# Reordering the front of a two-layer trunk whose long second part gathers expert rows

**Profiler page.** The page is one execution under the profiler, slowest core; times in us unless marked ns, Lnnn a source line. Parts: engine busy times, 40 slices in busy tenths (PEclk is TensorE's granted clock), DMA queues, the critical chain, the costliest instruction groups (busy, mean ns, idle before and its releaser), DMA issues.

```text
span 1692.2 us, 19596 instructions
## 1 busy us (share of the span) xinstructions
PE 1176.9 (70%) x6696; PEld 483.0 (29%) x6696; DVE 1057.1 (62%) x2444; ACT 475.1 (28%) x1499; POOL 609.5 (36%) x548
## 2 busy tenths in 40 slices
PE   6986686767757677677757688776676766655565
PEld 2545331222313224333213256322222211100100
DVE  2553667665455575666676674676467777777744
ACT  1302533222223232222233321232233322332221
POOL 0000334544223434334344432344344544444441
PEclk8998787779868868877878799987787766677766
DMA  9754989999999999999999999999999999999995
GB/s 383 284 196 142 395 315 422 421 421 421 421 421 421 420 421 420 420 418 420 421 421 421 417 420 418 410 394 422 422 421 421 421 422 420 419 421 421 422 420 231
DMA packets 92856, 667.87 MB, mean 395 GB/s; under 512 B 10428, under 2 KB 10940, under 8 KB 11860
## 3 DMA queue, kind: packets, MB, share of 16 engines
q0 software_dynamic: 73728, 536.90, 76.7%
q1 hardware_dynamic: 19028, 129.71, 19.1%
HBM read 665.52 MB, written 1.05 MB: 394 GB/s over the span
## 4 chain that ended last, share of the span: by engine, by line
DMA 39%; PE 32%; DVE 15%; issue 6%; ACT 5%; POOL 1%; ACTq 0%; DVEq 0%; POOLq 0%; SPq 0%
DMA t_ring<-in_uv,t_ids 36%; PE p_t L783 6%; PE p_a L838 5%; DVE t_ring L1268 5%; PE p_b L838 4%; PE p_a L765 3%; PE p_b L649 2%; PE p_a L649 2%; ACT L1022 1%; PE p_b L765 1%; DMA t_wring<-in_w_conv 1%; POOL t_ring L552 1%; ACT t_wt L1028 1%; PE p_t L821 1%; PE p_a L746 1%
## 5 line engine op out<-in xcount | busy, mean ns | idle before, releaser
L552 POOL DMA_INDIRECT t_ring<-in_uv,t_ids x512 | 573.4, 1120 | 1054.1 <-PE p_a L838 473.1
L1268 DVE CUSTOM_DVE_ANT_0 t_ring<-t_ring,t_hrep 128x1024 f32<-128x1024 f32 x512 | 629.6, 1247 | 436.5 <-DMA t_ring<-in_uv,t_ids 274.5
L838 PE MATMUL p_b<-t_ring,t_wt 128*32 128x512 f32 x1024 | 347.7, 847 | 236.1 <-ACT t_wt L1028 234.2
L838 PE MATMUL p_a<-t_ring,t_wt 128*32 128x512 f32 x1024 | 318.7, 767 | 219.6 <-ACT t_wt L1028 218.6
L1022 ACT ACTIVATE t_gel<-t_dots 128x1 f32<-128x1 f32 x512 | 102.7, 201 | 637.0 <-DVE t_dots L1268 629.0
L1028 ACT ACTIVATE t_wt<-t_wg,t_gel 128x32 f32<-128x32 f32 x512 | 164.5, 321 | 104.9 <-PE p_a L838 34.7
L838 PEld LDWEIGHTS p_b<-t_ring,t_wt 128*32 128x32 f32 x1024 | 42.5, 125 | 483.4 <-ACT t_wt L1028 479.8
L838 PEld LDWEIGHTS p_a<-t_ring,t_wt 128*32 128x32 f32 x1024 | 41.8, 120 | 402.1 <-ACT t_wt L1028 386.3
L783 PE MATMUL p_t<-t_hT,t_wring 128*128 128x128 f32 (+1 forms) x768 | 126.1, 326 | 3.5 <-ACT t_hT L905 2.3
L783 PEld LDWEIGHTS p_t<-t_hT,t_wring 128*128 128x128 f32 x768 | 113.4, 203 | 31.7 <-issue 23.3
L1022 ACT ACT_TABLE_LOAD x35 | 44.9, 1283 | 55.0 <-DVE t_dots L1268 54.8
(11 more groups left out here) (170 smaller groups left out, 1032.8 us busy)
## 6 DMA issues: line engine op xcount, KB each, us to landing
t_wring<-in_ada SPq DMA_DIRECT2D x48, 1024.0 KB, 9.5
t_wring<-in_w_q SPq DMA_DIRECT2D x24, 1024.0 KB, 10.7
t_wring<-in_w_conv SPq DMA_DIRECT2D x24, 1024.0 KB, 11.0
t_wring<-in_w_out SPq DMA_DIRECT2D x16, 1024.0 KB, 8.8
t_ring<-in_uv,t_ids POOLq DMA_INDIRECT x512, 18.1
t_hrep<-in_w_in SPq DMA_DIRECT2D x4, 1024.0 KB, 11.5
t_ring<-in_w_in SPq DMA_DIRECT2D x4, 1024.0 KB, 23.1
t_x<-in_x SPq DMA_DIRECT2D x1, 1024.0 KB, 7.5
```

The lines of the kernel that those rows point to most:

```text
L552: nc.gpsimd.indirect_dma_start(out=ring[:, u % RING, :], out_offset=None, in_=a[f"uv{v // CHUNKS}"], in_offset=bass.IndirectOffsetOnAxis(a ...
L838: last = nc.tensor.matmul(bank[BLK * b:BLK * b + BLK, :], wt[:, n % 2, s, :], ring[:, u % RING, D + half * NT:D + (half + 1) * NT], start= ...
L1268: last = nc.vector.tensor_tensor_reduce(out=ring[:, u % RING, 0:D], in0=ring[:, u % RING, 0:D], in1=hrep[:, v % CHUNKS, u % QUAD, :], scal ...
```

**Starting point.**

- time, median of 3 runs: 1696.3 us (1695.48 to 1698.12)
- time of the profiled execution: 1693.97 us
- its span: 1692.2 us
- TensorE busy: 1176.9 us (70%)
- VectorE busy: 1057.1 us (62%)
- ScalarE busy: 475.1 us (28%)
- GpSimd busy: 609.5 us (36%)
- mean granted TensorE clock: 0.788
- moved by DMA: 667.87 MB, mean 395 GB/s
- of it gathered: 536.90 MB

**Task.**

```python
c_act = jax.nn.silu(c)
for layer in range(DEPTH):
    mod = c_act @ ada_w[layer] + ada_b[layer]
    sh1, sc1, g1, sh2, sc2, g2 = [m[:, None, :] for m in jnp.split(mod, 6, axis=-1)]
    h = rms_norm(x, norm_mix_g[layer]) * (1.0 + sc1) + sh1
    if layer % 2 == 0:
        proj = h @ ab_w_in[e]
        q, k, v, u = jnp.split(proj, [D_ATTN, 2 * D_ATTN, 3 * D_ATTN], axis=-1)
        q = rms_norm(q.reshape(b, s, N_HEADS_A, HEAD_DIM), ab_q_gain[e])
        k = rms_norm(k.reshape(b, s, N_HEADS_A, HEAD_DIM), ab_k_gain[e])
        y_attn = dilated_sliding_attention(q, k, v)
        y_pool = multiscale_pool(u, pool_w[e], pool_scale[e])
        y = jnp.concatenate([y_attn, y_pool], axis=-1) @ ab_w_out[e]
    else:
        y = short_gated_conv(h, conv_w_in[o], conv_w[o], conv_w_out[o])
    x = x + g1 * y
    h = rms_norm(x, norm_ffn_g[layer]) * (1.0 + sc2) + sh2
    x = x + g2 * peer_ffn(h, ...)   # gathers rows u_tab[expert], v_tab[expert]
```

**Patch.** The order of the front is written anew. Tiles 4 to 9 of layer 0 stay VectorE's, now named one by one, and their halves stand earlier in the list relative to the `mod` that uses them. `in 2 1` (the value columns of chunk 1) moves behind the first head's route stages, `qknorm 1` behind `in 3 1`, the chunk-1 stages `qkT`, `pool` and `poolout` from behind the copies of the hidden rows (`replicas`) into the middle of the norm ahead of routing, and `replicas` behind the relay. The front's buffers are put into other slots of the gather ring, with other waits per slot ahead of the first nine gathers; five of these are issued at gather 0 and the others at gather 1, with the gate weights `wg` between. The modulation lanes in the gathered part get other bounds (`STEP` is 2, so a bound of 28 is gather 56).

```diff
@@ -49,7 +49,7 @@
 IN_TILES = 4
 CONV_PAIRS = KC // 2
 
-VECTOR_PARTS = ((0, 2), (0, 3), (0, 4))
+VECTOR_TILES = [(0, i) for i in (4, 5, 6, 7, 8, 9)]
 
 SHARED = 4
 ROW_PARTS = (2, 5)
@@ -68,8 +68,6 @@
     def mods(layer, parts):
 
         tiles = [2 * part + half for part in parts for half in range(2)]
-        if (layer, parts[0]) in VECTOR_PARTS:
-            return [s for i in tiles for s in (("dmod", layer, i, 0), ("dmod", layer, i, 1), ("mod", layer, i))]
         steps = [("modpart", layer, tiles[0])]
         for this, after in zip(tiles, tiles[1:]):
             steps += [("modpart", layer, after), ("mod", layer, this)]
@@ -151,14 +149,13 @@
             lane(mods(layer, (5,)), g0 + 30, g0 + 46)
         else:
             lane(attention(1) + projection(1) + normed(1, 1), g0 + 1, g0 + 17)
-            lane(mods(layer, (5,)), g0 + 20, g0 + 36)
+            lane(mods(layer, (5,)), g0 + 18, g0 + 27)
         lane(replicas(vb), g0 + 50, g0 + 60)
         end = g0 + 66
         lane([("finish", va)], end, end + 1)
         if layer + 1 < LAYERS:
             nxt = va + CHUNKS
-            lane(mods(layer + 1, (0, 1)), g0 + 36, g0 + 46)
-            lane(mods(layer + 1, (2, 3, 4)), g0 + 46, end)
+            lane(mods(layer + 1, (0, 1, 2, 3, 4)), g0 + 28, end)
             lane(normed(nxt, 0) + convolution(nxt) + projection(nxt) + normed(nxt, 1), end + 1, g0 + 112)
             lane(replicas(nxt), g0 + 114, g0 + 124)
     for v in range(VISITS):
@@ -168,17 +165,20 @@
 
 
 
-    d = iter([s for part in (2, 3, 4) for s in mods(0, (part,)) if s[0] == "dmod"])
-    order = [("norm", 0, 0)] + mods(0, (0, 1)) + normed(0, 0)[1:]
-    order += [("in", 0, 0), ("norm", 1, 0), next(d), ("in", 1, 0), next(d)] + normed(1, 0)[1:]
-    order += [("qknorm", 0), ("mod", 0, 4), ("in", 2, 0), next(d), ("qkT", 0, 0), ("qkT", 0, 1), next(d), ("in", 3, 0)]
-    order += [("score", 0, 0), ("mod", 0, 5), ("pool", 0), ("score", 0, 1), next(d), ("in", 0, 1), ("probT", 0, 0), next(d)]
-    order += [("poolout", 0), ("value", 0, 0), ("mod", 0, 6), ("in", 1, 1), next(d), ("probT", 0, 1), ("qknorm", 1), next(d)]
-    order += [("value", 0, 1), ("outp", 0, 0), ("mod", 0, 7), ("attout", 0), next(d), ("in", 2, 1), ("attT", 0), next(d)]
-    order += [("outp", 0, 1), ("mod", 0, 8), next(d), ("in", 3, 1), next(d), ("out", 0, 0), ("out", 0, 1), ("mod", 0, 9)]
-    order += [("outread", 0, 0), ("outread", 0, 1)] + normed(0, 1)
-    order += queries(0, [0]) + between(routing(0, [0]), queries(0, [1]) + replicas(0), 1)
-    order += [("qkT", 1, i) for i in range(2)] + [("pool", 1), ("poolout", 1)]
+    d = iter([("dmod", *tile, half) for tile in VECTOR_TILES for half in range(2)])
+    order = [("norm", 0, 0)] + mods(0, (0, 1))
+    order += normed(0, 0)[1:]
+    order += [("in", 0, 0), ("norm", 1, 0), next(d), next(d), ("in", 1, 0), next(d)] + normed(1, 0)[1:]
+    order += [next(d), ("mod", 0, 4), ("qknorm", 0), ("in", 2, 0), next(d), ("mod", 0, 5), ("qkT", 0, 0), ("qkT", 0, 1)]
+    order += [next(d), ("in", 3, 0), ("score", 0, 0), next(d), ("pool", 0), ("score", 0, 1), next(d), ("mod", 0, 6)]
+    order += [("in", 0, 1), ("probT", 0, 0), ("value", 0, 0), ("poolout", 0), next(d), ("mod", 0, 7), ("in", 1, 1), next(d)]
+    order += [("probT", 0, 1), ("value", 0, 1), ("outp", 0, 0), ("attout", 0), ("mod", 0, 8), ("in", 3, 1), ("qknorm", 1)]
+    order += [next(d), next(d), ("attT", 0), ("outp", 0, 1), ("mod", 0, 9), ("out", 0, 0), ("out", 0, 1)]
+    order += [("outread", 0, 0), ("outread", 0, 1), ("norm", 0, 1), ("qkT", 1, 0), ("qkT", 1, 1), ("pool", 1)]
+    order += [("poolout", 1)] + normed(0, 1)[1:]
+    first = routing(0, [0])
+    order += queries(0, [0]) + first[:-1] + [("in", 2, 1)] + queries(0, [1]) + first[-1:]
+    order += replicas(0)
     lane([("wg", 0, 0)] + routing(0, [1]), 0, 3)
     for n in range(VISITS * GG):
         order += [("gather", *divmod(n, GG))] + at[n]
@@ -190,6 +190,7 @@
         nth[stage] = counts[stage[0]] = counts.get(stage[0], -1) + 1
     routes = [stage for stage in order if stage[0] == "route" and stage[3] == 2]
     keys_in_order = [stage for stage in order if stage[0] == "key"]
+    summed_tiles = [stage for stage in order if stage[0] == "mod"]
     queries_in_order = [stage for stage in order if stage[0] == "query"]
 
 
@@ -331,18 +332,18 @@
         carry = flat_at(5900, 2 * KC, "p (k t) -> p k t", k=KC)
 
 
-        qk = ring[:, RING - 1, :].rearrange("p (c n) -> p c n", c=CHUNKS)
-        sq = ring[:, RING - 2, 0:1024]
-        utok = ring[:, RING - 2, 1024:2048].rearrange("p (c n) -> p c n", c=CHUNKS)
-        poolm = ring[:, RING - 3, 0:1536].rearrange("p (w g t) -> p w g t", w=3, g=GROUPS)
-        poolw = ring[:, RING - 3, 1536:2048].rearrange("p (g t) -> p g t", g=GROUPS)
-        dT = ring[:, RING - 4, 0:1024].rearrange("p (c g t) -> p c g t", c=CHUNKS, g=GROUPS)
+        qk = ring[:, 2, :].rearrange("p (c n) -> p c n", c=CHUNKS)
+        sq = ring[:, 3, 0:1024]
+        utok = ring[:, 3, 1024:2048].rearrange("p (c n) -> p c n", c=CHUNKS)
+        dT = ring[:, 5, 0:1024].rearrange("p (c g t) -> p c g t", c=CHUNKS, g=GROUPS)
+        poolm = ring[:, 6, 0:1536].rearrange("p (w g t) -> p w g t", w=3, g=GROUPS)
+        poolw = ring[:, 6, 1536:2048].rearrange("p (g t) -> p g t", g=GROUPS)
 
         def w_in_at(n):
 
             if n < 4:
                 return hrep[:, n // 2, n % 2 * 2:n % 2 * 2 + 2, :].rearrange("p b d -> p (b d)")
-            return ring[:, n - 4, :]
+            return ring[:, (7, 8, 0, 1)[n - 4], :]
 
         cand = sb("cand", [P, 2, PK * PK])
         cand, cand2, s2 = cand[:, 0, :], cand[:, 1, :], cand[:, 1, 0:NKEY]
@@ -539,13 +540,17 @@
                 v, g = divmod(n, GG)
                 if g % HG == 0:
                     wait_read(pool, "relay", v, g // HG)
-                if n < 4:
-                    wait_full(pool, "in", 2 + n // 2, 1)
-                elif n < LEAD:
+                if n < 2:
+                    wait_full(pool, "in", 3, 1)
+                elif n == 2:
+                    wait_full(pool, "qkT", 1, 1)
+                elif n == 5:
                     wait_full(pool, "poolout", 1)
+                elif n in (3, 6):
                     wait_full(pool, "pool", 1)
-                    wait_full(pool, "qkT", 1, 1)
-                else:
+                elif 7 <= n < LEAD:
+                    wait_full(pool, "in", 2, 1)
+                elif n >= LEAD:
                     wait_summed(pool, n - LEAD)
                 for s in range(GS):
                     u = GS * n + s
@@ -557,9 +562,12 @@
             def gather(v, g):
                 n = GG * v + g
                 if n == 0:
-                    for m in range(LEAD - 1):
+                    for m in range(5):
                         fetch(m)
-                if n + LEAD - 1 < VISITS * GG:
+                elif n == 1:
+                    for m in range(5, LEAD + 1):
+                        fetch(m)
+                elif n + LEAD - 1 < VISITS * GG:
                     fetch(n + LEAD - 1)
 
             def wg_(v, h):
@@ -589,7 +597,7 @@
 
             def modpart(layer, i):
 
-                if i == 0 and layer == 0:
+                if nth["modpart", layer, i] == 0:
                     pe.wait_ge(silu_step, 4)
                 bank = open_bank("modpart", layer, i)
                 for half in range(2):
@@ -604,21 +612,22 @@
             def mod_(layer, i):
 
                 n = MOD_TILES * layer + i
-                if (layer, i // 2) in VECTOR_PARTS:
+                if (layer, i) in VECTOR_TILES:
                     pe.wait_ge(mod_added, nth["dmod", layer, i, 1] + 1)
                 else:
                     wait_read(pe, "modpart", layer, i)
                 bank = open_bank("mod", layer, i)
+                sums = modsum[:, i % 2, :]
                 if n == 0:
                     pe.wait_ge(mod_consts, 32)
                 if i // 2 in ROW_PARTS:
-                    nc.tensor.matmul(bank[:, :], ones[:, 0:1].to_broadcast([P, P]), modsum[:, i % 2, :],
+                    nc.tensor.matmul(bank[:, :], ones[:, 0:1].to_broadcast([P, P]), sums,
                                      start=True, stop=False)
                     last = nc.tensor.matmul(bank[:, :], ident[0:MOD_ROWS, n:n + 1].to_broadcast([MOD_ROWS, P]),
                                             adab[0:MOD_ROWS, :], start=False, stop=True)
                 else:
                     for j in range(4):
-                        last = nc.tensor.matmul(bank[:, j:j + 1], modsum[:, i % 2, j * P:(j + 1) * P], ones[:, 0:1],
+                        last = nc.tensor.matmul(bank[:, j:j + 1], sums[:, j * P:(j + 1) * P], ones[:, 0:1],
                                                 start=True, stop=True)
                 last.then_inc(full_of("mod", layer, i), 1)
 
@@ -870,9 +879,9 @@
 
                 wait_full(act, "modpart", layer, i)
                 n = MOD_TILES * layer + i
```

(14 more changed lines are left out.)

**Outcome.** Run time stayed within half a per cent, down by 0.25%.

| | before | changed |
|---|---|---|
| time, median of 11 runs | 1696.09 us (1691.89 to 1700.11) | 1690.75 us (1689.08 to 1697.5) |
| ratio of changed to before | | 0.9975, 95% interval 0.9965 to 0.9984 |
| time of the profiled execution, its span | 1693.97, 1692.2 us | 1697.5, 1695.7 us |

The change gains 0.25%, about 4 to 5 us.

A forecast was written before the change was run, and what follows sets the result against it. Transfers bind the gathered part, so the start of gathering sets the end: about 12 us regained less 4 us lost gives 8 us, plus 3 us from gate weights, together 11 us: 1685 us, between 1676 and 1693.

The forecast's parts named there:

- an earlier first gather: End of the front: the first gather starts about 8 us before its 164.9 us.
- earlier gate weights: GpSimd at the first gathers: weights behind five issues, not nine; first weighted sum up to 6 us earlier, half counted.
- The direction: Whole kernel: faster by over 0.2% with chance 0.83, within 0.2% 0.09, slower 0.08.
- the late part is bound by transfers: Gathered part: transfers bind, 421 GB/s at a DMA share of 1.01 in a late stretch; the change moves the same bytes.
- the rearranged lanes: Modulation lanes among the gathers, layer 0 part 5 and layer 1 parts 0 to 4: only shift loads, counted as nothing.
- Of the 19.3 us I take back about 12: Front before gathering: reordering sums, normalisation and an input tile regains about 12 us of TensorE's held time.
- its strongest counter-case: Front: VectorE holds normalisations behind sums with late weights, no gain, pooling's 4 us added: 1700 us; slower had chance 0.08.
- The 4 us lost: Norm ahead of routing: chunk 1's transposes and pooling now inside it, with ScalarE's copies, lose an estimated 4 us.
- routing covers the moved input tile: Behind the first key: VectorE's routing covers the chunk 1 input tile moved there, which cost 8.9 us before.

The follow-up runs named there:

- the changed kernel's second trace: The changed kernel timed once more with no edit, against the kernel before: median 1689.95 us of 12 runs, ratio 0.9972; its profiled execution took 1688.46 us.

**Why the prediction was wrong in its size.**

It forecast 1685 us, 11 us gained, by 8 us from an earlier first gather and 3 us from earlier gate weights. Measured were 4 to 5 us (ratio 0.9975, interval 0.9965 to 0.9984, and 0.9972 when timed again). The direction held, the composition did not. Behind 260 us the bytes still to be moved took their time at 413.7 to 414.3 GB/s in all eight traces, so the difference arises ahead of that.

The main cause of the gain is the point at which gathered tiles begin to be used up, and not the point at which gathering starts. In the kernel before TensorE's first weighted sum comes 17.1 us behind the first gather, since ScalarE waits for gate weights that GpSimd makes only after nine gather issues and, among these, a wait of 4.6 us for the pooling of chunk 1. In the changed kernel the gap is 10.7 to 10.9 us in two traces, and the first sum waits for the copies of the hidden rows instead. In the kernel before, with nothing changed but the gate weights made after four issues, the time fell by 0.44% (interval 0.29 to 0.59%), against 0.25% (0.16 to 0.35%) by the whole change. Undoing only that placement in the changed kernel, nine issues first, cost about 1 us, within the noise. The gap then rises only to 12.8 us, since the wait among the issues is gone as well. So early gate weights are shown to pay in the old front; how the gain of the whole change is shared between their place and the wait that is gone is not settled.

Why this pays is seen in the stretch behind it. From the first sum to 250 us the attention, output projection and routing of the next work are mixed with the sums, and the core moved 351 GB/s from 170 to 250 us before and 382 in the changed kernel's second trace, while from 260 us on both move 418 or 419. In that trace the sums keep their lead: 5.4 us at the first, 4.7 us at the one that lies 66 us later. After that, transfers bind, and the lead stays as bytes already moved: 297 instead of 289 GB/s over the first 260 us are 2.1 MB, or 5 us at 420 GB/s. The changed kernel's first trace does not show it. There the core moved 353 GB/s from 170 to 250 us at a lower granted clock, and the sums, 1.9 us ahead at the first, were 4.7 us behind at the later one. So the gain rests on the timed runs, and one trace shows how it can come about.

Point by point:

- That the late part is bound by transfers, and that the rearranged lanes count for nothing, held. Late stretches moved 421 GB/s before and after, and with the lanes put back alone the ratio was 0.9973 against 0.9972. The Trainium skill (DMA: Bandwidth & Descriptors, Where 436 GB/s comes from) gives 435 GB/s as the ceiling of the ports into SBUF and names the HBM share of about 358 GB/s as what binds transfers from HBM. The traces, 417 to 420 GB/s over 1410 us with one core at work, agree with the first as a ceiling and exceed the second, so the measurement decides here.
- "Of the 19.3 us I take back about 12" is the step that failed. The 19.3 us were 10.4 us in which the chain waited for VectorE's sums of modulation tile 7, and 8.9 us of an input tile of chunk 1 that the change moves behind the first key. From the start of the first input tile to the end of the output projection the old front took 97.7 and 96.7 us in two traces, and the new one 96.9, 90.2, 94.2, 88.6 and 91.2 us in the five traces that share it, 92.2 in the mean: 5 us taken back, between 0 and 9 from one execution to the next. What came back is work that moved away, and no waiting: TensorE was busy for 91.2 and 90.4 us of this stretch in the old front and for 85.1 us in the mean of the new one, and stood for 6.5 us before and 5.7 to 8.8 us after. Of the 10.4 us it had stood for only 5.4, with other products to work on in the rest, and new waits took the place of that one.
- One of these new waits is shown to cost time. The new order put the sums of modulation tile 5 ahead of the first query/key normalisation, and their last weights land at 58.4 us; VectorE idled 4.6 us, and the transposes behind it began 29.4 us after the start of the first input tile instead of 25.9 us. With the normalisation put first they began after 25.5 us, for a median 2.3 us lower, with intervals that overlap. Another is only seen: the output weights, in slots that VectorE's last sums free behind the other normalisation, held the chain for 5.0 us, for 0.9 us of which TensorE stood. The prediction had named the first of the two, sums with late weights that hold up the normalisations, as its strongest counter-case and priced it in the whole time, at 1700 us; it came true in the front alone.
- The 4 us lost by listing the pooling of chunk 1 inside the norm ahead of routing was the right mechanism and nearly the right size. From the end of the output projection to the first query it took 17.8 to 18.0 us in four traces (16.9 us with the normalisation put first) instead of 12.9 and 13.1, so 5 us, which is all that the order of the inputs had gained. With the norm listed behind the pooling this fell to 11.8 us and the median from 1689.95 to 1684.84 us.
- That routing covers the moved input tile held. From the first query to the first gather it took 17.6 to 19.3 us with the tile of 6.9 us inside, and 18.1 to 18.3 us without it.
- So the first gather did not come 8 us earlier. It came at 169.2, 166.0 and 168.3 us in three traces of this front with its early gate weights, against 164.9 before and 166.2 in the old front with the gate weights made early. The first input tile itself started between 35.7 and 40.1 us in the eight traces, so these differences are no larger than those between executions.
- The earlier gate weights were priced at 3 us, half of 6 us. The gap from the first gather to the first sum shrank by 6.3 us, and as the first gather did not move forward, this term is the one left to carry the gain.

Put together, in the mean of these traces, the front gained 5 us by its inputs, gave 5 us back in the norm, and the earlier use of tiles is what is left.

**What to carry to other kernels.**

Where a ring of transfers feeds a chain of engines, look for two moments, the first transfer and the first use: if the stretch behind is slower in using than in arriving, the second one sets the end, and a small preparation that stands in an in-order queue behind the issues is worth moving. An in-order engine should not meet a sum whose weights land late while work that others wait for stands behind it; compare the landing of each load with the stage that follows it in the list. Stages that nothing needs yet should not be listed inside a chain of dependent steps across three engines, even where the engine that computes them is idle: here the copy listed ahead of it on ScalarE, and not TensorE, made it wait.

**What was not expected of the hardware.**

The granted clock of TensorE differs between executions of one kernel in the same stretch, and in part the rate goes with it. From 170 to 250 us it was 0.77 in the changed kernel's first trace and 0.83 in its second, at 353 and 382 GB/s. Over all eight traces the order by clock in that stretch (0.74, 0.77, 0.79, 0.81, 0.83, 0.83, 0.84, 0.89) is from 0.79 up also the order by rate (355, 353, 351, 376, 382, 383, 385, 388). In the first trace the clock was at 0.50, the level of 1.2 GHz, from 210 to 230 us, with TensorE busy for 9.5 of the first 10 us; in the second it was 0.83 and 0.98 there. In the 10 us ahead of this TensorE was busy for 6.9 us in both. Whether the waiting lowers the clock or the clock lengthens the waiting these runs do not tell. Single executions of the changed kernel lie over 8 us apart, more than the whole change is worth, and one trace of each kernel gave the wrong sign here.
